# A hybrid layer with 32 routed experts: six fixed places for the expert weights, a shorter way to the first one-hot, the gather by banks, and a first projection of unscaled inputs

### Which function is being tuned?

```python
SEQ, D, E, F = 256, 1024, 32, 512                  # float32 throughout
proj = rms_norm(h, norm1_w) @ w_in                 # 11 groups of 256 columns
o_a, o_b, o_c, o_d = hgrn2(...), s5(...), rwkv7(...), rglru(...)
h = h + rms_norm_by_group(concat(o_a, o_b, o_c, o_d)) @ w_out
xt = rms_norm(h, norm2_w)
coarse = xt @ coarse_w + coarse_b                  # 4 groups, the best one taken
fine = fine_of_that_group(xt) + fine_b             # 8 experts, the best two taken
y = 0
for e in range(E):                                 # combine is 0 but for a token's two experts
    y += combine[:, e:e+1] * ((silu(xt @ w_gate[e]) * (xt @ w_up[e])) @ w_down[e])
out = rms_norm(h + y, final_norm_w)
```

### Which lines change?

- The six units of a set each get one fixed place: four in `ring`, two in `spread`, the last of these over what was `work`. Unit 4 and the three pieces of unit 5 are loaded ahead of the first set, the pieces of unit 5 as the tiles beneath them are given up. A later unit waits for the same unit of the set before it.
- Routing: the first one-hot is built from ranks alone; which expert of a triple owns the fourth block is worked out behind it. Only a triple in which exactly one expert has more than 32 tokens now gives the block to it. The ranks are in another PSUM bank.
- Gather: each of the two banks signals by itself, ScalarE copies a bank when it is there, and the first gate unit waits for the first bank only. The gate products wait for the column offsets (`routed` 1), the up products for the rest (`routed` 2).
- First projection: `x_plain` is the input times `norm1_w` without the row's rstd. Group 0 is projected from it, and VectorE multiplies by rstd as it takes the bank over. The product for the mean square follows the first half of group 0. The square of the second half of the input moves from VectorE to ScalarE.
- On VectorE the reduction of S5's angles comes after the scaled inputs and group 0, the first half of the S5 tables after the mixes of `wag` and `k`, and the second half after that of `v`.

```diff
@@ -66,11 +66,12 @@
 SETS = TRIPLES + 1
+EARLY = 4 * NB * (SEQ + 1) + 4 * NB * SEQ
+FAR = 4104
...
 UNITS = 6 * SETS
-LATE = 4
@@ -81,16 +82,9 @@
-def home(n):
-    return n if n < LATE else (n - LATE - 1) % RING
-def occupant(n):
-    return max(m for m in range(n) if m != LATE and home(m) == home(n))
 def arrived(n):
-    return sum(16 * len(members(m // 6)) for m in range(n + 1) if m != LATE and home(m) == home(n))
+    return sum(16 * len(members(t)) for t in range(n // 6 + 1))
@@ -127,13 +121,13 @@
         ring = sb("ring", [P, RING * UNIT])
-        spread = sb("spread", [P, 8192 + 4 * NB * (SEQ + 1) + 4 * NB * SEQ])
-        work = sb("work", [P, 18, 512])
+        spread = sb("spread", [P, 8192 + EARLY + 18 * 512])
+        work = spread[:, 8192 + EARLY:].rearrange("p (n t) -> p n t", t=512)
...
-        early = spread[:, 8192:]
+        early = spread[:, 8192:8192 + EARLY]
@@ -348,6 +341,7 @@
         xT_t = xs[:, :].rearrange("p (c t) -> p c t", c=DC)
+        x_plain = ring[:, 22528:24576].rearrange("p (c t) -> p c t", c=DC)
@@ -391,8 +385,8 @@
         held = rt[:, 384:448].rearrange("p (b e) -> p b e", b=TB)
-        step = rt[0:1, 448:448 + 2 * TRIPLES]
-        step_i = rt[0:1, 480:480 + TRIPLES + 1].bitcast(I32)
+        step = rt[:, 448:448 + TRIPLES]
+        step_i = rt[0:1, 480:480 + TRIPLES].bitcast(I32)
@@ -407,23 +401,20 @@
         PW = spread[:, 3840:4096].rearrange("p (b s) -> p b s", b=TB)
-        PWT = spread[:, 4096:4352]
-        junk = spread[:, 4352:5376]
-        def piece(n, x):
-            if n == LATE:
-                a = (5632, 8192, 10240)[x]
-                return spread[:, a:a + PIECE]
-            a = home(n) * UNIT + x * PIECE
-            return ring[:, a:a + PIECE]
+        PWT = lxp[:, :, :].rearrange("p b t -> p (b t)")[:, 0:256]
+        junk = w(0, 2)
+        def unit_home(n):
+            u = n % 6
+            return (ring, u * UNIT) if u < RING else (spread, FAR + (u - RING) * UNIT)
...
         def piece_cols(n, x, a, b):
-            return piece(n, x)[:, a:b]
+            t, o = unit_home(n)
+            return t[:, o + x * PIECE + a:o + x * PIECE + b]
...
         def chosen_cols(n, steps, a, b):
-            if n == LATE:
-                return spread[:, bass.ds(steps + (5632 + a), b - a)]
-            return ring[:, bass.ds(steps + (home(n) * UNIT + a), b - a)]
+            t, o = unit_home(n)
+            return t[:, bass.ds(steps + (o + a), b - a)]
@@ -443,14 +434,16 @@
+            def load_piece(n, x):
+                t, u = n // 6, n % 6
+                src = (wg_d, wg_d, wu_d, wu_d, wd_d, wd_d)[u]
+                sp.dma_start(piece_cols(n, x, 0, PIECE), src[expert(members(t)[x]), :, (u % 2) * PIECE:(u % 2 + 1) * PIECE]).then_inc(unit_full[u], 16)
             def load_unit(n):
-                t, u = n // 6, n % 6
-                for x, k in enumerate(members(t)):
-                    src = (wg_d, wg_d, wu_d, wu_d, wd_d, wd_d)[u]
-                    sp.dma_start(piece(n, x), src[expert(k), :, (u % 2) * PIECE:(u % 2 + 1) * PIECE]).then_inc(
-                        late_full if n == LATE else unit_full[home(n)], 16)
-            for n in range(LATE - 1):
+                for x in range(len(members(n // 6))):
+                    load_piece(n, x)
+            for n in range(RING - 1):
@@ -470,11 +463,16 @@
             sp.wait_ge(wo_mm, 4)
-            load_unit(LATE)
-            for n in range(LATE + 1, UNITS):
-                sp.wait_ge(unit_used[occupant(n) % 6], occupant(n) // 6 + 1)
+            load_unit(RING)
+            load_piece(RING + 1, 0)
+            sp.wait_ge(x2c_kept, 2)
+            load_piece(RING + 1, 1)
+            sp.wait_ge(logit_mm, 2)
+            load_piece(RING + 1, 2)
+            for n in range(6, UNITS):
+                sp.wait_ge(unit_used[n % 6], n // 6)
                 load_unit(n)
-            sp.wait_ge(routed, 1)
+            sp.wait_ge(routed, 2)
@@ -609,9 +607,6 @@
-            pe.wait_ge(sq_dve, 1)
-            i = mm(ps[2][:, 0:SEQ], ones[:, :], w(0)[:, 0:SEQ], start=True, stop=True)
-            i.then_inc(ms_mm, 1)
@@ -620,10 +615,10 @@
                 for c in range(DC):
-                    if g == 0 and b == 0:
-                        pe.wait_ge(xn_ready, c + 1)
+                    if g <= 1 and b == 0:
+                        pe.wait_ge(xn_ready, DC * g + c + 1)
                     i = mm(ps[g % 2][:, b * SEQ:(b + 1) * SEQ], win(g)[:, c, b * P:(b + 1) * P],
-                           xT_t[:, c, :], start=c == 0, stop=c == DC - 1)
+                           (x_plain if g == 0 else xT_t)[:, c, :], start=c == 0, stop=c == DC - 1)
@@ -641,6 +636,9 @@
                 project(g, 0)
+                if g == 0:
+                    pe.wait_ge(sq_dve, 1)
+                    mm(ps[2][:, 0:SEQ], ones[:, :], w(0)[:, 0:SEQ], start=True, stop=True).then_inc(ms_mm, 1)
@@ -941,11 +939,11 @@
             pe.wait_ge(consts, 5)
-            mm(ps[4][:, 0:32], prefix, M[:, 0, :], start=True, stop=True)
-            mm(ps[4][:, 32:64], prefix, M[:, 1, :], start=True, stop=False)
-            mm(ps[4][:, 32:64], ones[:, :], M[:, 0, :], start=False, stop=True)
-            mm(ps[4][:, 64:96], ones[:, :], M[:, 0, :], start=True, stop=False)
-            mm(ps[4][:, 64:96], ones[:, :], M[:, 1, :], start=False, stop=True).then_inc(rank_mm, 1)
+            mm(ps[5][:, 0:32], prefix, M[:, 0, :], start=True, stop=True)
+            mm(ps[5][:, 32:64], prefix, M[:, 1, :], start=True, stop=False)
+            mm(ps[5][:, 32:64], ones[:, :], M[:, 0, :], start=False, stop=True)
+            mm(ps[5][:, 64:96], ones[:, :], M[:, 0, :], start=True, stop=False)
+            mm(ps[5][:, 64:96], ones[:, :], M[:, 1, :], start=False, stop=True).then_inc(rank_mm, 1)
@@ -955,7 +953,8 @@
                                start=tb == 0, stop=tb == TB - 1)
-                i.then_inc(gath_mm, 1)
+                    if c % 4 == 3:
+                        i.then_inc(gath_mm, 1)
@@ -969,10 +968,12 @@
-            def products(bank, t, u0, steps, late=None):
+            def products(bank, t, u0, steps):
...
                     n = 6 * t + u
-                    pe.wait_ge(*((late_full, 48) if n == LATE else (unit_full[home(n)], arrived(n))))
+                    pe.wait_ge(unit_full[u], arrived(n))
+                    if u < 2:
+                        pe.wait_ge(xg_kept, t * 2 + u + 1)
@@ -991,17 +992,15 @@
             def experts(t):
-                steps = late = None
-                if t < TRIPLES:
-                    steps = pe.value_load(step_i[:, t:t + 1], min_val=0, max_val=2 * PIECE)
-                    late = pe.value_load(step_i[:, TRIPLES:TRIPLES + 1], min_val=0, max_val=10240 - 5632) if t == 0 else steps
-                pe.wait_ge(xg_kept, t * 2 + 2)
+                steps = pe.value_load(step_i[:, t:t + 1], min_val=0, max_val=2 * PIECE) if t < TRIPLES else None
...
                     scatter()
+                if t == 0:
+                    pe.wait_ge(routed, 2)
@@ -1018,7 +1017,7 @@
                     pe.wait_ge(xg_kept, t * 2 + 4)
-                products((d0, d1), t, 4, steps, late)
+                products((d0, d1), t, 4, steps)
@@ -1083,6 +1082,8 @@
             link(A.activation(col[:, 0:2], pcs("lam"), ACT.Exp, scale=-1.0))
+            act.wait_ge(s_x, 16)
+            A.activation(w(2, 2), xs[:, 1024:2048], ACT.Square).then_inc(sq_act, 1)
@@ -1108,7 +1109,7 @@
             tables(SIGM)
-            keep(0)
+            act.wait_ge(proj_kept, 1)
@@ -1248,20 +1249,19 @@
             tables(SIN_TANH)
-            act.wait_ge(gath_mm, 1)
-            def keep_xg():
+            def keep_xg(t):
                 for q in range(2):
+                    act.wait_ge(gath_mm, t * 2 + q + 1)
...
-            keep_xg()
+            keep_xg(0)
...
                 if not last:
-                    act.wait_ge(gath_mm, t + 2)
-                    keep_xg()
+                    keep_xg(t + 1)
@@ -1325,10 +1325,14 @@
             link(tt(lev[:, :, :], lev[:, :, :], m_strict[:, :].unsqueeze(1).broadcast_to([P, LEVELS, CH]), MUL), vconst)
-            dve.wait_ge(s_x, 16)
-            link(tt(w(2, 2), xs[:, 1024:2048], xs[:, 1024:2048], MUL))
-            dve.wait_ge(sq_act, 1)
+            dve.wait_ge(s_par, 16)
+            dve.wait_ge(s_x0, 16)
+            for c in range(DC):
+                if c == DC // 2:
+                    dve.wait_ge(s_x, 16)
+                link(ts(x_plain[:, c, :], xT_t[:, c, :], pc("norm1", c), None, MUL), xn_ready)
+            dve.wait_ge(sq_act, 2)
@@ -1349,14 +1353,17 @@
             link(ts(ang[:, 1, :, :], ang[:, 1, :, :], math.pi / 2, None, ADD))
-            af = ang.rearrange("p r j n -> p (r j n)")
-            reduce_angle(af, angk.rearrange("p r j n -> p (r j n)"))
-            link(ts(af, af, 3.141592, -3.141592, ALU.min, ALU.max), s5_th)
...
                 link(stt(xT_t[:, c, :], xT_t[:, c, :], pc("norm1", c), rstd[:, :], MUL, MUL), xn_ready)
```

(143 more changed lines are left out.)

### What did one profiled run look like?

One profiled execution on the slowest core, in us unless ns is written; L12 is line 12 of the kernel. 1 busy time (PEld: TensorE's weight loads), 2 busy tenths in 40 slices (PEclk: granted clock), 3 DMA queues, 4 the chain that ended last, 5 costly groups with the idle time before them and its releaser, 6 DMA issues.

```text
span 728.6 us, 10012 instructions
## 1 busy us (share of the span) xinstructions
PE 572.1 (79%) x4286; PEld 289.0 (40%) x4286; DVE 224.8 (31%) x431; ACT 106.9 (15%) x189; POOL 22.8 (3%) x59
## 2 busy tenths in 40 slices
PE   0999999767788799788767777677976778768885
PEld 0888887445443554232312323123231232313231
DVE  7985479956962711010100101001010010101013
ACT  2123331116301401010000100001000010000103
POOL 2260000000000000000000000000000000000000
PEclk9999999897789889998989999899898998989998
DMA  8942140037102339999999999999999999999991
GB/s 340 390 174 96 81 163 19 23 111 295 59 1 77 164 138 423 422 421 419 422 422 418 422 424 419 421 423 419 421 422 421 420 423 420 421 421 420 421 379 65
DMA packets 32315, 223.29 MB, mean 306 GB/s; under 512 B 3600, under 2 KB 3728, under 8 KB 6288
## 3 DMA queue, kind: packets, MB, share of 16 engines
q1 hardware_dynamic: 32272, 222.65, 74.3%
HBM read 221.59 MB, written 1.05 MB: 306 GB/s over the span
## 4 chain that ended last, share of the span: by engine, by line
DMA 47%; PE 38%; DVE 10%; ACT 2%; SPq 2%; issue 1%; DVEq 0%; ACTq 0%
DMA ring<-in_w_up 16%; DMA ring<-in_w_gate 16%; DMA ring<-in_w_down 14%; PE banks L625 11%; PE banks L986 11%; PE banks L839 4%; PE banks L990 2%; PE banks L956 1%; PE banks L743 1%; SPq L450 1%; DMA xs<-in_xT 1%; DVE spread L1500 1%; PE banks L821 1%; PE banks L963 1%; PE banks L934 1%
## 5 line engine op out<-in xcount | busy, mean ns | idle before, releaser
L986 PE MATMUL banks<-ring,spread 128*32 (+1 forms) x1888 | 249.1, 676 | 97.6 <-DMA ring<-in_w_gate 45.2
L986 PEld LDWEIGHTS banks<-ring,spread 128*32 128x32 f32 x1888 | 64.3, 122 | 274.4 <-issue 244.7
L625 PE MATMUL banks<-xs,ring 128*128 128x256 f32 x352 | 81.7, 391 | 5.5 <-DVE xs L1359 5.5
L1772 DVE TENSOR_TENSOR spread<-kept_hq,work 128x256 f32<-128x256 f32 x23 | 9.7, 421 | 234.9 <-PE banks L986 212.0
L625 PEld LDWEIGHTS banks<-xs,ring 128*128 128x128 f32 x352 | 68.2, 196 | 18.4 <-issue 8.8
L1808 DVE TENSOR_TENSOR spread<-banks,spread 128x512 f32<-128x512 f32 x11 | 11.6, 1058 | 148.9 <-PE banks L986 139.3
L963 PE MATMUL banks<-spread 128*128 128x512 f32 x88 | 40.7, 605 | 1.2 <-ACT spread L1267 1.2
L1255 ACT COPY spread<-banks 128x512 f32<-128x512 f32 x22 | 11.8, 589 | 192.6 <-PE banks L956 192.6
L956 PE MATMUL banks<-spread,sml 128*128 128x128 f32 x176 | 36.9, 293 | 3.5 <-DVE spread L1772 3.5
L956 PE MATMUL banks<-spread,work 128*128 128x128 f32 x176 | 35.7, 286 | 0.0
L956 PEld LDWEIGHTS banks<-spread,sml 128*128 128x128 f32 x176 | 28.4, 203 | 12.2 <-issue 8.6
(11 more groups left out here) (406 smaller groups left out, 493.0 us busy)
## 6 DMA issues: line engine op xcount, KB each, us to landing
ring<-in_w_gate SPq DMA_DIRECT2D x64, 1024.0 KB, 20.9
ring<-in_w_up SPq DMA_DIRECT2D x64, 1024.0 KB, 20.3
ring<-in_w_down SPq DMA_DIRECT2D x61, 1024.0 KB, 20.9
ring<-in_w_in SPq DMA_DIRECT2D x11, 1024.0 KB, 18.3
spread<-in_w_out SPq DMA_DIRECT2D x1, 4096.0 KB, 14.4
spread<-in_w_down SPq DMA_DIRECT2D x3, 1024.0 KB, 7.1
xs<-in_xT SPq DMA_DIRECT2D x2, 512.0 KB, 4.7
xs<-in_x SPq DMA_DIRECT2D x1, 1024.0 KB, 6.0
```

Source lines behind the costliest of these rows:

```text
L625: i = mm(ps[g % 2][:, b * SEQ:(b + 1) * SEQ], win(g)[:, c, b * P:(b + 1) * P], xT_t[:, c, :], start=c == 0, stop=c == DC - 1)
L986: m_ = mm(out_bank[rows, :], lhs[:, c, rows], wt, start=c == 0, stop=c == last, tile_position=(0, TILE * k))
L1772: return tt(dst.rearrange("p b (x s) -> p b x s", x=4), iota32.unsqueeze(1).unsqueeze(1).broadcast_to([P, TB, 4, TILE]), rt[:, 128:224].re ...
```

### How fast was the old version?

| | before |
|---|---|
| median of 3 runs | 731.25 us (730.52 to 732.28) |
| the profiled execution, its own time | 730.33 us |
| its span in the profile | 728.6 us |
| TensorE matmul busy | 572.1 us (79%) |
| VectorE, ScalarE, GpSimd busy | 224.8, 106.9, 22.8 us |
| DMA, mean over the span | 306 GB/s, 223.29 MB |
| the chain that ended last | DMA 47%, TensorE 38%, VectorE 10% |
| TensorE at line 986, busy and idle before | 249.1 us and 97.6 us |
| TensorE's granted clock, mean | 0.915 of full speed |

### Did it help?

Run time went down by 2.5%.

The changed kernel takes 712.79 us (median of 4 runs, 711.12 to 713.86) against 730.94 us of the kernel before (median of 4, one more run than ahead of the prediction): the ratio is 0.9746, 95% interval 0.9731 to 0.9762, so 2.5% faster. The profiled execution has a span of 710.7 us against 728.6 us, 17.9 us less.

What follows compares the result with a forecast made beforehand. From the first reloaded piece on, the expert-weight stream was taken to bound the kernel, by its start and the bytes left. Pieces 7.5 us, routing 2.7 us and projections 6 us summed to 16 us, so 715 us, between 710 and 722 us.

Steps and rivals of the forecast that it cites:

- Three more pieces ahead of the stream: Queue gap between the fifth unit's issue and the first set's use: three 1.05 MB pieces fit, taking 7.5 us off the stream.
- Unscaled first projection: Start of the kernel: raw inputs let the first group run from about 11 us, not 18.58 us; counted as 6 us.
- the deduction from 7.5 to 6 us: First projections: up to 7.5 us, counted as 6 for S5 constants 11 us later, GpSimd's 16 us and VectorE's added work.
- Routing and gather: Rank to one-hot: ten operations become four, 1.5 us less; 1.25 us between gather and first products goes; together 2.7 us.
- The way to slower: VectorE's postponed angles and tables cost 10 us, more loads slow the stream 3% (13 us): near 738 us; chance of slower 0.04.

### Why was the prediction right, and which terms were too small?

715 us was forecast, between 710 and 722 us, and 712.8 us was measured. What made the kernel 2.5% faster is that its stream of expert weights, which runs at 421 GB/s from the first reload to the last set, starts 10.3 to 11.4 us earlier (255.31 us against 265.65 and 266.74 us in two traces of before) and has 3.1 MB less to carry, which is 7.5 us. The forecast summed three gains.

- **Three more pieces ahead of the stream, forecast 7.5 us: right.** They were to fill the idle queue while the router works. From the first reload to the end of the span the changed kernel takes 455.4 us and the kernel before 462.95 us. With the three pieces put back into the stream, and all else of the change kept, it was 462.9 us, and the kernel took 719.2 us. With the first part or the one-hot undone and the pieces left early, it stayed at 455.2 to 455.5 us. Loads took 26.5 us from issue to landing in the changed kernel against 20.9 us, but at the same rate: they only stood longer in the queue.
- **Unscaled first projection, forecast 6 us: right in mechanism, too small.** TensorE starts 7.74 us earlier and is 7.95 us ahead from 34 us on. With only this first part undone (group 0 from scaled inputs, VectorE in its old order) the kernel took 721.1 us, 8.3 us more by the medians and 8.9 us by the ratios. The step that missed was the deduction from 7.5 to 6 us. It held that the constants of S5 (the second mixer) would come 11 us later, that GpSimd would take 16 us over them, about until TensorE wants them, and that VectorE's postponed work would get in the way. They did come 10.6 us later (GpSimd begins at 41.24 us and not 30.66), but GpSimd was done after 9.7 us, at 50.9 us, and TensorE came to the result at 58.9 us and did not wait. TensorE was still 7.95 us ahead at its last projection (114.39 against 122.34 us), and at the issue of unit 4, near 229 us, 7.8 us ahead of the second trace of before.
- **Routing and gather, forecast 2.7 us: too small by the traces, not settled by the times.** From the rank to the one-hot it is 0.95 us and not 2.47 us, the 1.5 us forecast; eleven small operations became four, not ten as the forecast counted. The second bank's copy runs beside the first products (251.71 against 251.61 us), and the wait of 1.25 us ahead of them is gone, as forecast. With all parts of the change undone that wait was back, 1.36 us, and the way from the gather's start to the first product took 8.08 us; with only the first one-hot late, and each bank awaited by itself, it took 6.72 us at the same slow clock. What the forecast left out is the clock: TensorE now waits 2.02 us and not 3.55 us ahead of the gather, and does the gather's first 1.4 us at the full clock. The stretch from unit 4 to the first reload is 3.6 us shorter than in the second trace of before and 4.4 us shorter than in the first. In the two traces of before the gather itself took 6.58 and 7.97 us after the same wait, so the size of this part depends on the execution. In whole times, the one-hot moved back behind eight small operations costs 0.9 us by the medians and 1.5 us by the ratios, with about 2 us to either side.
- **The way to slower** was a stream slowed by 3% by more loads in flight, and VectorE's postponed work in TensorE's way. Neither came. The stream kept 421 GB/s. TensorE waited for VectorE once between 20 and 130 us, for 0.5 us, as in the kernel before.

A trap lay in the two first traces. Unit 4 came 5.95 us earlier, which looks like the forecast 6 us to the digit. The first trace of before had kept its full clock from 151 to 160 us; a second trace of the same program had not, and issued unit 4 1.8 us later. The agreement was chance: against the second trace the early start is worth 7.8 us, and with the first part undone unit 4 came 8.1 us later.

### What carries over to other kernels?

Where a stream of fixed rate sets the end, two numbers give the gain before anything is built: when its first reload can be issued, and how many bytes are left then. Any quiet time of the queue ahead of it is then worth filling, down to single pieces that fit where a tile has just been given up. Places beyond that brought nothing here: with the six places kept, but the first reload no earlier and no byte less to stream, the kernel took 732.0 us, as before. A difference of 2 us between two single traces can be the granted clock of one execution: trace the kernel before a second time, or undo the part, before putting it down to the change.

### What did the runs show of the hardware?

**The clock.** With the first one-hot built behind eight more small operations, TensorE waited 3.70 us for it. It then began the gather's products at the lower level, 1.2 GHz (granted clock 0.50), and kept it for 6.2 us of work. The clock had read 1.00 for the first 3.1 us of that wait. In the changed kernel, after 2.02 us without work, the gather begins at 246.21 us:

```profile
246.00:247.00 1.00, 0.79 (x7) 0.79 (x8) 0.85 (x5) 0.00 (x0) 0.00 (x0) 1.00 0.17 66
247.00:248.00 1.00, 1.00 (x10) 1.00 (x9) 0.84 (x5) 0.00 (x0) 0.00 (x0) 0.81 0.00 0
248.00:250.00 2.00, 2.00 (x11) 2.00 (x11) 1.69 (x10) 0.59 (x1) 0.00 (x0) 0.50 0.00 0
250.00:251.00 1.00, 1.00 (x7) 1.00 (x6) 0.08 (x1) 0.00 (x0) 0.00 (x0) 0.50 0.00 0
251.00:252.00 1.00, 1.00 (x10) 0.64 (x13) 0.14 (x1) 0.29 (x1) 0.00 (x0) 0.99 0.00 0
```

It began at 2.4 GHz, fell to 1.2 GHz after 1.4 us although it was busy again, and came back near 251 us. With the wait of 3.70 us filled by products that nobody reads, it stayed at 2.4 GHz. A short idle stretch can thus be paid for after it is over. By the Trainium skill, "TensorE: Matmul & The Clock Gate", Part 1, the throttled state is the default and activity releases it. The return near 251 us, with TensorE busy, agrees. At the start of the execution the granted clock reads 1.00 before TensorE has done anything, and only the rate of the first products (four per microsecond, later seven) shows a slow start.

**GpSimd beside VectorE.** The same 128x8 operations of GpSimd took 1.18 us in the kernel before and 0.22 to 0.25 us after, by what VectorE did at the time. Before, beside products of two 128x1024 operands:

```profile
34.80 1.22 DVE L1375 TENSOR_TENSOR spread<-spread 128x1024 f32<-128x1024 f32 x1
34.90 1.18 POOL L552 TENSOR_TENSOR s5c<-s5c 128x8 f32<-128x8 f32 x1
36.06 1.23 DVE L1376 TENSOR_TENSOR spread<-spread 128x1024 f32<-128x1024 f32 x1
36.16 1.18 POOL L553 TENSOR_TENSOR s5c<-s5c 128x8 f32<-128x8 f32 x1
```

and after, beside short scans of 128x64:

```profile
43.19 0.29 DVE L1402 TENSOR_TENSOR_SCAN spread<-cst,spread 128x64 f32<-128x64 f32 x1
43.25 0.22 POOL L549 TENSOR_TENSOR s5c<-s5c,par 128x8 f32<-128x8 f32 x1
...
43.51 0.29 DVE L1402 TENSOR_TENSOR_SCAN spread<-cst,spread 128x64 f32<-128x64 f32 x1
43.55 0.25 POOL L550 TENSOR_TENSOR s5c<-s5c 128x8 f32<-128x8 f32 x1
```

In both kernels each of these GpSimd operations ends within 0.1 us of the VectorE instruction beside it (43.55 + 0.25 = 43.51 + 0.29), which looks like waiting for it: its time is then that of VectorE's instruction. The Trainium skill, "GPSIMD Engine Reference", section 1, has the two engines share their SBUF interfaces, with contention where VectorE has two inputs in SBUF. These rows agree. With VectorE's old order put back, together with the rest of the first part, the operations took 1.18 us again:

```profile
35.18 1.22 DVE L1373 TENSOR_TENSOR spread<-spread 128x1024 f32<-128x1024 f32 x1
35.28 1.18 POOL L550 TENSOR_TENSOR s5c<-s5c 128x8 f32<-128x8 f32 x1
```

It goes the other way too. A later GpSimd operation (64x128) took 0.53 us in the kernel before and 1.42 us after, where VectorE's postponed 128x1024 products now stand beside it (from 51.72 us).
